# Weight transfers of four steps into a ring of four slots, in place of two steps into a ring of eight

## The chip, the cores and the metric

The kernel runs as one program on all 8 cores of one Trainium2 chip; each core has its own inputs and computes its own part of the tokens and of the recurrent state. A core has TensorE (PE), VectorE (DVE), ScalarE (ACT), GpSimd (POOL) and SyncE (SP), and 16 DMA engines that move data between HBM and SBUF. SP issues the weight transfers. The metric is the device time in microseconds of the slowest core, from one launch.

## What is computed

One step of a decoder layer, in f32, for a prompt of 272 tokens (16 of them meta tokens) and for 8 running sequences of 8 new tokens. Cut to what matters:

```python
xn = rmsnorm(x, g_mix)
z = xn @ w_in + b_in            # w_in: 2048 x 11272 (q, k, v, gates, o, u, c, b, ga, gb)
h, state = mlstm_fn(q, k, v, ig, lf)          # recurrent state C, n, m of 4 heads
h_a = sigmoid(zo) * h
y_b = zb * conv(zc * zu)
merged = sigmoid(zga) * (h_a @ p_a) + sigmoid(zgb) * (y_b @ p_b)
x = x + merged @ w_o            # 2048 x 2048
u = relu(rmsnorm(x, g_ffn) @ w_up)            # 2048 x 8192
x = x + (u * u) @ w_down        # 8192 x 2048
```

Outputs are the normed rows of prompt and samples, and the new recurrent and convolution states.

## The kernel before

Each core owns 42 token rows (2 rows of halo, 32 of the prompt, 8 of one running sequence). They fit one matmul as its stationary side, so all weights of the layer are streamed through every core once, as the moving side. The stream is cut into 498 **steps**; a step is a weight block of 128 rows by 1024 columns of f32, 512 KB. Steps belong to **strips** (`STRIPS`: q, u, k00 to k31, c, b, o, ga, gb, pb, v, pa, wo0, wo1, up0 to up7, dn0 to dn3), and `STEPS` gives their order: q is steps 0 to 15, the state's own block stands at steps 168 and 169 (`in_c_own`, from another tensor), wo0 and wo1 are 210 to 241, up0 to up7 242 to 369, dn0 to dn3 370 to 497.

Precision is kept by splitting: for step g ScalarE writes the rounded high part (`w_high`, line 573), VectorE subtracts it from the raw block (`w_low`, line 827), and PE multiplies both with the activations, which are split in high and low parts too (84 columns for 42 tokens; four matmuls of 512 columns a step, in `weights`, lines 1226 and on). PE adds 1 to `step_used` when a step is done. `w_high` has four buffers (`WR = 4`), so ScalarE splits step t + 4 after the work of step t beside it.

The raw blocks lie in a ring, `raw[P, RING, CHUNK, SW]`, with `CHUNK = 2` steps in a slot and `RING = 8` slots; `w_low` has the same shape. SP runs `load(n)` for each chunk in turn: it waits until the chunk that held the slot has been used up (`step_used`, or `native_used` for a slot of the keys' and values' weights) and issues one DMA. A chunk has one semaphore; ScalarE waits for it at the chunk's first step. The last three chunks are issued as two DMAs each, with a semaphore for each step. After chunks 4, 5 and 6 SP also issues the three pieces of `x_all` (all tokens, 1 MB, 1 MB and 640 KB), which ScalarE squares beside steps 8, 11 and 14 (`sum_squares`).

The keys and values of all tokens for one head are a side product, over 16 blocks of 128 features. Their weights (`in_kv_w`) aren't split; they come in `NKV = 8` chunks of two blocks (384 KB) that take a ring slot each, and PE multiplies them straight from `raw` (`keys_values(k)`), one block ahead of a step, two steps in succession, every 12 steps from step 242 on (`KV_AT`). The last is at step `KV_END = 327`. ScalarE copies the result (`kv_tok`: `k_tok`, `v_tok`) beside step `KV_END + 1`, and GpSimd then makes 8 copies masked by sequence (`v_by_sequence`, line 517), which stand in its program ahead of the `u_sq` of strip up`VALUES_AFTER`, here up5. For each up strip, PE folds it three steps after its end, ScalarE applies relu (`u_relu`, line 718) four steps after it, GpSimd squares (`u_sq`, line 523), and ScalarE waits for that and writes `u_high_low` (line 724) five steps after the end. `states` runs from step `C0 = KV_END + 14`. All engines run their programs in the order written; every wait is on a semaphore, and what stands behind a waiting instruction on its engine waits too.

Of the kernel before, what the change touches and what calls it, by code (L numbers as in the profile page):

```python
# [38 lines left out]
SW = 1024  # L39
SB = SW // P  # L40
HALF = SW // 2
DB = DK // P
# [4 lines left out]
KVW = DK + DH  # L47
# [26 lines left out]
ID = {n: i for i, n in enumerate(NAMES)}  # L74
# [29 lines left out]
STEPS = stream_order()  # L104
NSTEP = len(STEPS)
# [12 lines left out]
PLACE_BEFORE, FBANK_BEFORE = before(PLACE), before(FBANK)  # L118
CHUNK = 2

# [26 lines left out]
for _g in range(0, NSTEP, CHUNK):  # L147
    if _g in UNSPLIT:
        CHUNKS.append(UNSPLIT[_g])
    CHUNKS.append(("w", _g // CHUNK))  # L150
CHUNK_OF = {c: n for n, c in enumerate(CHUNKS)}
LAST = 3
RING = 8
WR = 4
# [15 lines left out]
def build(nc, w_stream, c_own, kv_w, x_own, x_all, vecs, gate_w, gate_b, m0, kv_b, c_state, consts, rconsts,  # L170
          y_out, cp_out, cs_out, m_out, z_out):
    with ExitStack() as ctx:
        def sem(name):
            return ctx.enter_context(nc.semaphore(name))
# [5 lines left out]
        with ExitStack() as gen:  # L180
            raw = tile("raw", [P, RING, CHUNK, SW], stack=gen)
# [103 lines left out]

        landed = [sem(f"chunk_landed{s}") for s in range(RING)]
        last_landed = [sem(f"second_step_landed{c}") for c in range(LAST)]
        high_done, low_done, step_used = sem("high_done"), sem("low_done"), sem("step_used")
# [57 lines left out]

        X_ALL_AFTER = [4, 5, 6]
        Y_PARTS = [(0, KD // 2), (KD // 2, KD)]
# [5 lines left out]
        def _(sp):  # L354
            def load(n):
                kind, c = CHUNKS[n]
                if n >= RING:

                    old, o = CHUNKS[n - RING]
# [5 lines left out]
                if n >= len(CHUNKS) - LAST:  # L365

                    for k in range(CHUNK):
                        sp.dma_start(raw[:, n % RING, k], w_stream[c - 1][:, SW * k:SW * (k + 1)]) \
                          .then_inc(last_landed[n - len(CHUNKS)] if k == CHUNK - 1 else landed[n % RING], 16)
                elif kind == "w":  # L370
                    src = c_own if c == STATE_CHUNK else w_stream[c - (c > STATE_CHUNK)]
                    sp.dma_start(to, src).then_inc(landed[n % RING], 16)  # L372
                else:
                    sp.dma_start(to[:, 0:KVK * KVW], kv_w[c]).then_inc(landed[n % RING], 16)

# [165 lines left out]
        def _(act):  # L541
# [17 lines left out]
            def split(g):  # L559
                n = CHUNK_OF[("w", g // CHUNK)]  # L560
                if g % CHUNK == 0:
                    act.wait_ge(landed[n % RING], 16 * (n // RING + 1))
                elif n >= len(CHUNKS) - LAST:
                    act.wait_ge(last_landed[n - len(CHUNKS)], 16)
                if g >= WR:
                    act.wait_ge(step_used, g - WR + 1)
                if g == NSTEP - 1:

                    for b in range(2):
                        c = slice(HALF * b, HALF * (b + 1))  # L570
                        a.activation(wh[:, g % WR, c], raw[:, n % RING, g % CHUNK, c], ACT.Copy).then_inc(high_done, 1)
                else:
                    a.activation(wh[:, g % WR], raw[:, n % RING, g % CHUNK], ACT.Copy).then_inc(high_done, 1)  # L573

# [236 lines left out]
        def _(dve):  # L811
# [9 lines left out]
            def split(g):  # L821
                n = CHUNK_OF[("w", g // CHUNK)]
                parts = 2 if g == NSTEP - 1 else 1
                for b in range(parts):
                    c = slice(SW // parts * b, SW // parts * (b + 1))
                    dve.wait_ge(high_done, g + 1 + b)
                    v.tensor_tensor(wl[:, n % RING, g % CHUNK, c], raw[:, n % RING, g % CHUNK, c], wh[:, g % WR, c].bitcast(F32),  # L827
                                    ALU.subtract).then_inc(low_done, 1)
# [395 lines left out]
        def _(pe):  # L1224
# [29 lines left out]
            def weights(g):  # L1254
                i, k = STEPS[g]
                name, last = NAMES[i], STRIPS[i][4] - 1
                low = wl[:, CHUNK_OF[("w", g // CHUNK)] % RING, g % CHUNK]
                if k == 0 and PLACE_BEFORE[i] is not None:
# [89 lines left out]

            def unsplit_chunk(kind, c):
                n = CHUNK_OF[(kind, c)]  # L1350
                pe.wait_ge(landed[n % RING], 16 * (n // RING + 1))
                return raw[:, n % RING].rearrange("p c n -> p (c n)")

            def keys_values(k):

                c, kk = divmod(k, KVK)
                if k == 0:
                    pe.wait_ge(s_yg, YB)
                    pe.wait_ge(posted, ID["wo0"] + 1)
                w = unsplit_chunk("kv", c)[:, KVW * kk:KVW * (kk + 1)]  # L1360
                for n, (k0, nk) in enumerate(KEYS):
# [285 lines left out]
```

## Time and profile before

| | |
|---|---|
| time, median of 3 runs | 837.5 us (829.35, 837.5, 843.54) |
| time of the profiled execution | 829.91 us |
| span of the slowest core (core 6) in it | 828.1 us |
| spans of the other cores | 817.4 to 823.7 us |
| busy, core 6: PE / DVE / ACT / POOL | 712.3 / 660.6 / 564.9 / 89.4 us |
| moved by DMA, core 6 | 271.31 MB, mean 328 GB/s |
| weight transfers of 1024 KB (SP) | 245, median 16.7 us from issue to landing |
| transfers of the keys' and values' weights, 384 KB | 8, median 13.3 us |

Busy shares of the engines are averages over stretches with different limits. A landing time holds the time that a transfer spends behind those issued earlier on its queue. Rows of the trace name a line of the kernel, the engine, the operation and its tiles, and in brackets the idle time before it and what ended that.

### The profile page before, as it was taken

The numbers are of one execution on the slowest core, as the hardware profiler recorded it, in microseconds if no ns is written. First come the engines' busy times: TensorE is split into PE (matmuls) and PEld (weight loads), VectorE is DVE, ScalarE is ACT, GpSimd is POOL, SyncE is SP. The second block draws the span as 40 slices with busy tenths as digits, with TensorE's granted clock in tenths as the row PEclk, the third lists the DMA queues.
The fourth block names the chain that finished last, engine by engine and source line by source line (L and its number), as shares of the span: only waits on it lengthen the run. The fifth ranks groups of instructions, "written<-read, shape, count | busy, mean of one in ns | idle before, by whom it ended". The sixth has DMA issues, their size and how long they took to land.

```text
span 828.1 us, 12144 instructions; the slowest of 8 cores (817.4 to 828.1 us)
## 1 busy us (share of the span) xinstructions
PE 712.3 (86%) x3178; PEld 436.8 (53%) x3178; DVE 660.6 (80%) x683; ACT 564.9 (68%) x630; POOL 89.4 (11%) x85
## 2 busy tenths in 40 slices
PE   3688999998998999798889989889977787787786
PEld 1344766654665788464455545545534333353575
DVE  2669798888778999999787777778877777887876
ACT  4578686776776778477666666668756666676664
POOL 1001004000000131300000101117121000000000
PEclk9979699997898999799999999999999999999998
DMA  8999999999899899999999999999999999999993
GB/s 271 316 350 346 337 336 327 342 346 344 276 303 344 281 335 343 345 339 332 343 344 339 331 341 347 337 330 343 342 316 334 336 347 341 339 337 340 343 331 134
DMA packets 39181, 271.31 MB, mean 328 GB/s; under 512 B 4481, under 2 KB 5025, under 8 KB 6998
## 3 DMA queue, kind: packets, MB, share of 16 engines
q1 hardware_dynamic: 38168, 267.70, 95.6%
q0 software_dynamic: 480, 2.35, 0.8%
q10 hardware_dynamic: 472, 0.51, 0.3%
q8 instruction: 32, 0.52, 0.3%
q14 instruction: 29, 0.24, 0.1%
HBM read 268.98 MB, written 1.55 MB: 327 GB/s over the span
## 4 chain that ended last, share of the span: by engine, by line
PE 40%; DMA 36%; DVE 9%; ACT 6%; issue 6%; POOL 2%; SPq 1%; DVEq 0%; ACTq 0%; POOLq 0%
PE ps L1226 39%; DMA raw<-in_w_stream 34%; DVE w_low L827 7%; ACT w_high L573 5%; POOL v_by_sequence L517 2%; DMA raw<-in_kv_w 2%; PE ps L1337 1%; SPq L372 0%; ACT x_all_T L607 0%; SPq L382 0%; POOL merged L494 0%; DVE x_T L1072 0%; DVE z_c L1045 0%; ACT L676 0%; PE ps L1415 0%
## 5 line engine op out<-in xcount | busy, mean ns | idle before, releaser
L827 DVE TENSOR_TENSOR w_low<-raw,w_high 128x1024 fp32r<-128x1024 f32 x499 | 603.7, 1248 | 145.2 <-ACT w_high L573 140.1
L573 ACT ACTIVATE w_high<-raw 128x1024 fp32r<-128x1024 f32 x497 | 501.7, 1050 | 206.0 <-DMA raw<-in_w_stream 111.6
L1226 PE MATMUL ps<-w_high,x_own_high_low 128*84 128x512 f32 x544 | 194.7, 441 | 20.6 <-ACT w_high L573 19.3
L1226 PE MATMUL ps<-w_low,x_own_high_low 128*84 128x512 f32 x544 | 185.1, 423 | 22.2 <-DVE w_low L827 20.9
L1226 PEld LDWEIGHTS ps<-w_low,x_own_high_low 128*84 128x84 f32 x544 | 80.9, 162 | 95.7 <-issue 69.9
L1226 PEld LDWEIGHTS ps<-w_high,x_own_high_low 128*84 128x84 f32 x544 | 80.4, 162 | 74.2 <-issue 51.5
L1226 PE MATMUL ps<-w_low,u_high_low 128*84 128x512 f32 (+1 forms) x320 | 87.1, 369 | 31.9 <-DVE w_low L827 31.4
L1226 PE MATMUL ps<-w_high,u_high_low 128*84 128x512 f32 (+1 forms) x320 | 85.4, 364 | 5.5 <-ACT w_high L573 5.2
L1226 PEld LDWEIGHTS ps<-w_low,u_high_low 128*84 128x84 f32 x320 | 41.6, 153 | 72.7 <-issue 70.7
L1226 PEld LDWEIGHTS ps<-consts,strip_rows 84*128 84x128 f32 (+1 forms) x544 | 70.1, 202 | 4.8 <-issue 1.0
L1226 PE MATMUL ps<-consts,strip_rows 84*128 84x42 f32 (+1 forms) x544 | 68.1, 288 | 0.2 <-ACT strip_rows L590 0.2
L1226 PEld LDWEIGHTS ps<-w_high,u_high_low 128*84 128x84 f32 x320 | 44.6, 153 | 29.6 <-issue 19.0
L1226 PE MATMUL ps<-raw,x_all_T 128*128 128x384 f32 (+1 forms) x96 | 35.5, 508 | 0.4 <-DMA raw<-in_kv_w 0.4
L523 POOL TENSOR_TENSOR u_sq<-u_relu 128x336 f32<-128x336 f32 x8 | 12.4, 1549 | 159.5 <-ACT u_relu L718 159.5
L1226 PE MATMUL ps<-w_low,merged_high_low 128*84 128x512 f32 x64 | 21.0, 409 | 6.4 <-DVE w_low L827 6.2
L1226 PEld LDWEIGHTS ps<-raw,x_all_T 128*128 128x128 f32 (+1 forms) x96 | 18.0, 189 | 13.3 <-issue 5.9
L466 POOL TENSOR_TENSOR y_T_high_low<-y_g,y_T_high_low 128x480 fp32r<-128x480 f32 (+1 forms) x6 | 13.0, 2164 | 109.4 <-ACT y_T_high_low L668 109.4
L1226 PE MATMUL ps<-w_high,merged_high_low 128*84 128x512 f32 x64 | 20.2, 397 | 0.4 <-ACT w_high L573 0.3
L537 POOL TENSOR_TENSOR x_g<-x_T,vecs 128x336 f32<-128x336 f32 (+2 forms) x3 | 1.5, 514 | 169.8 <-DVE x_T L1072 169.8
L517 POOL TENSOR_SCALAR v_by_sequence<-v_tok,consts 80x129 f32<-80x129 f32 x8 | 18.6, 2344 | 6.2 <-ACT v_tok L643 6.2
L1226 PEld LDWEIGHTS ps<-w_low,merged_high_low 128*84 128x84 f32 x64 | 7.7, 151 | 18.5 <-issue 17.4
L1226 PE MATMUL ps<-w_low,h_a_high_low 128*84 128x512 f32 x32 | 11.5, 445 | 3.7 <-DVE w_low L827 3.7
(263 smaller groups left out, 442.0 us busy)
## 6 DMA issues: line engine op xcount, KB each, us to landing
raw<-in_w_stream SPq DMA_DIRECT2D x245, 1024.0 KB, 16.7
raw<-in_kv_w SPq DMA_DIRECT2D x8, 384.0 KB, 13.3
raw<-in_w_stream SPq DMA_DIRECT2D x6, 512.0 KB, 18.8
x_tok<-in_x_all SPq DMA_DIRECT2D x2, 1024.0 KB, 25.2
C_state<-in_c_state POOLq DMA_DIRECT2D x1, 1032.0 KB, 12.7
c_sample_out<-C_state POOLq DMA_DIRECT2D x1, 1032.0 KB, 13.1
raw<-in_c_own SPq DMA_DIRECT2D x1, 1024.0 KB, 9.0
x_tok<-in_x_all SPq DMA_DIRECT2D x1, 640.0 KB, 33.4
```

What stands on the lines that cost most here:

```text
L466: g.tensor_tensor(yT_hl[:, 3 * b:3 * b + nb, :, NQ:Q2], yg[:, b % 2, 0:nb], yT_hl[:, 3 * b:3 * b + nb, :, 0:NQ].bitcast(F32), ALU.subtract ...
L517: g.tensor_scalar(vblk[:, i], vtok[0:nk, 2], con[0:nk, K_GRP + i:K_GRP + i + 1], None, ALU.mult).then_inc(s_vb, 1)
L523: g.tensor_tensor(u2[:, s % 2], ur[:, s % 2], ur[:, s % 2], ALU.mult).then_inc(s_u2, 1)
L537: g.tensor_tensor(xg[:, k], xT[:, k], per_block(vec[:, V_FIN + k0:V_FIN + k0 + nk], nk, NT), ALU.mult) \
L573: a.activation(wh[:, g % WR], raw[:, n % RING, g % CHUNK], ACT.Copy).then_inc(high_done, 1)
L827: v.tensor_tensor(wl[:, n % RING, g % CHUNK, c], raw[:, n % RING, g % CHUNK, c], wh[:, g % WR, c].bitcast(F32), ALU.subtract).then_inc(low ...
L1226: return nc.tensor.matmul(out, lhsT, rhs, start=start, stop=stop, skip_group_check=True)
L1337: ins = pe.transpose(M[b % 2][:, P * k:P * k + nk], xtok[0:nk, n, P * (4 * q + k):P * (4 * q + k + 1)], ident[0:nk, 0:nk])
```

## The change

A slot of the ring holds four steps, and the ring has four slots: the same 16 steps of SBUF. A full weight transfer is 2 MB, with 16 KB from each of 128 rows, in place of 1 MB and 8 KB. `w_stream` is laid out in HBM so that a chunk is contiguous. A list `chunks()` is built by step: chunks of four, one of two for the state's own block, and one chunk each for four groups of keys' and values' weights (768 KB, four blocks). The first chunk is issued as four transfers of one step, the last six steps also one by one (`SINGLE`, `step_landed`); in the chunk of steps 490 to 493 the first two go together. The pieces of `x_all` follow chunks 2, 3 and 4. `KV_EVERY` is 24 and `KVK` 4, so `KV_END` becomes 317, `C0` 331, and `VALUES_AFTER` 4.

```diff
-CHUNK = 2
+CHUNK = 4
-NKV = 8
+NKV = 4
 KVK = KD // NKV
-KV_EVERY = 12
+KV_EVERY = 24
 LEAD = 2
-UNSPLIT = {g + LEAD: ("kv", c) for c, g in enumerate(KV_AT)}
-STATE_CHUNK = START[ID["v"]] // CHUNK
-CHUNKS = []
...
-LAST = 3
-RING = 8
+OWN_AT = START[ID["v"]]
+def chunks():
+    out, g, kv = [], 0, 0
+    while g < NSTEP:
+        while kv < NKV and KV_AT[kv] + LEAD < g + CHUNK:
+            out.append(("kv", kv, 0))
+            kv += 1
+        end = OWN_AT if g < OWN_AT else OWN_AT + DB if g == OWN_AT else NSTEP
+        n = min(CHUNK, end - g)
+        out.append(("own" if g == OWN_AT else "w", g, n))
+        g += n
+    return out
+SINGLE = [g for g in [*range(CHUNK), *range(NSTEP - 6, NSTEP)] if CHUNK_OF[g][1] > 0]
+RING = 4
...
-        X_ALL_AFTER = [4, 5, 6]
+        X_ALL_AFTER = [2, 3, 4]
...
-                    if old == "w":
-                        sp.wait_ge(step_used, CHUNK * (o + 1))
+                    old, o, used = CHUNKS[n - RING]
+                    if old != "kv":
+                        sp.wait_ge(step_used, o + used)
...
+                    first = [g for g in range(g0, g0 + size + 1) if g == g0 + size or g in SINGLE][0] - g0
+                    sp.dma_start(to[:, 0:SW * first], src[:, 0:SW * first]).then_inc(landed[n % RING], 16)
+                    for k in range(first, size):
+                        sp.dma_start(raw[:, n % RING, k], src[:, SW * k:SW * (k + 1)]).then_inc(step_landed[g0 + k], 16)
```

SP at the program's start, before: `raw` is the ring, 128x2048 is a chunk of two steps, and the wait for a used slot first stands ahead of the ninth chunk.

```order
L376 DMA x_own<-in_x_own 42x2048
L372 DMA raw<-in_w_stream 128x2048 x5
L382 DMA x_tok<-in_x_all 128x2048
L372 DMA raw<-in_w_stream 128x2048
L382 DMA x_tok<-in_x_all 128x2048
L372 DMA raw<-in_w_stream 128x2048
L382 DMA x_tok<-in_x_all 80x2048
L372 DMA raw<-in_w_stream 128x2048 x77
```

SP at the same place, after: 128x1024 is one step, 128x4096 a chunk of four.

```order
L389 DMA x_own<-in_x_own 42x2048
L381 DMA raw<-in_w_stream 128x1024
L383 DMA raw<-in_w_stream 128x1024 x3
L381 DMA raw<-in_w_stream 128x4096 x2
L395 DMA x_tok<-in_x_all 128x2048
L381 DMA raw<-in_w_stream 128x4096
L395 DMA x_tok<-in_x_all 128x2048
L381 DMA raw<-in_w_stream 128x4096
L395 DMA x_tok<-in_x_all 80x2048
```

The three pieces of `x_all` have moved behind 12, 16 and 20 steps of weights, from behind 10, 12 and 14; the third now stands behind the first chunk that waits for a used slot.

PE at the first group of keys and values (step 242), before: `raw,x_all_T` is `keys_values`, `w_high` and `w_low` with `x_own_high_low` are the steps of up0.

```order
L1226 MATMUL ps<-raw,x_all_T 128x384 x2
L1226 MATMUL ps<-raw,x_all_T 80x384
L1226 MATMUL ps<-w_high,x_own_high_low 84x512 x2
L1226 MATMUL ps<-w_low,x_own_high_low 84x512 x2
L1226 MATMUL ps<-raw,x_all_T 128x384 x2
L1226 MATMUL ps<-raw,x_all_T 80x384
L1226 MATMUL ps<-w_high,x_own_high_low 84x512 x2
L1226 MATMUL ps<-w_low,x_own_high_low 84x512 x2
L1226 MATMUL ps<-w_high,x_own_high_low 84x512 x2
L1226 MATMUL ps<-w_low,x_own_high_low 84x512 x2
```

PE at the same place, after, from the group's second block on.

```order
L1239 MATMUL ps<-raw,x_all_T 128x384 x2
L1239 MATMUL ps<-raw,x_all_T 80x384
L1239 MATMUL ps<-w_high,x_own_high_low 84x512 x2
L1239 MATMUL ps<-w_low,x_own_high_low 84x512 x2
L1239 MATMUL ps<-raw,x_all_T 128x384 x2
L1239 MATMUL ps<-raw,x_all_T 80x384
L1239 MATMUL ps<-w_high,x_own_high_low 84x512 x2
L1239 MATMUL ps<-w_low,x_own_high_low 84x512 x2
L1239 MATMUL ps<-consts,strip_rows 128x42 x8
L1239 MATMUL ps<-raw,x_all_T 128x384 x2
L1239 MATMUL ps<-raw,x_all_T 80x384
```

Four blocks now stand in four successive steps, and the next group comes 24 steps after this one's start instead of 12.

ScalarE around the copies of keys and values (`k_tok`, `v_tok`), before: `w_high` is the split of a step, `u_high_low` the instruction that waits for GpSimd's `u_sq`.

```order
L642 ACTIVATE k_tok<-ps,wk_cols 128x256
L643 ACTIVATE v_tok<-ps 128x128
L642 ACTIVATE k_tok<-ps,wk_cols 80x256
L643 ACTIVATE v_tok<-ps 80x128
L573 ACTIVATE w_high<-raw 128x1024 x9
L588 ACTIVATE strip_rows<-ps,r_cols 84x512
L573 ACTIVATE w_high<-raw 128x1024 x4
L718 ACTIVATE u_relu<-ps 128x336
L573 ACTIVATE w_high<-raw 128x1024
L724 ACTIVATE u_high_low<-u_sq 128x8x42
```

ScalarE at the same copies, after.

```order
L655 ACTIVATE k_tok<-ps,wk_cols 128x256
L656 ACTIVATE v_tok<-ps 128x128
L655 ACTIVATE k_tok<-ps,wk_cols 80x256
L656 ACTIVATE v_tok<-ps 80x128
L586 ACTIVATE w_high<-raw 128x1024 x3
L601 ACTIVATE strip_rows<-ps,r_cols 84x512
L586 ACTIVATE w_high<-raw 128x1024 x4
L731 ACTIVATE u_relu<-ps 128x336
L586 ACTIVATE w_high<-raw 128x1024
L737 ACTIVATE u_high_low<-u_sq 128x8x42
```

Between the copies and the instruction that waits for `u_sq` there are 8 splits in place of 14; it is strip up4's, and GpSimd's 8 `v_by_sequence` now stand ahead of that strip's `u_sq`.

## Rows read from the trace of the kernel before

**Rows 1.** Busy time by stretch, core 6; engine (xinstructions), granted clock, DMA share, GB/s.

```profile
core 6: us, PE busy (x) PEld busy (x) DVE busy (x) ACT busy (x) POOL busy (x), PEclk, DMA share, GB/s
...
80.00:200.00 120.00, 114.83 (x550) 74.55 (x550) 102.73 (x104) 87.33 (x106) 10.48 (x14) 0.92 1.00 338
200.00:245.00 45.00, 43.58 (x191) 26.40 (x191) 37.04 (x58) 31.83 (x38) 0.56 (x1) 0.86 0.92 309
245.00:290.00 45.00, 41.95 (x202) 29.12 (x201) 38.21 (x57) 31.43 (x35) 2.21 (x1) 0.92 0.91 301
...
400.00:540.00 140.00, 126.28 (x521) 73.96 (x520) 107.63 (x101) 94.79 (x106) 13.46 (x12) 0.99 1.00 340
...
606.00:800.00 194.00, 151.50 (x610) 81.64 (x609) 148.49 (x129) 127.54 (x133) 6.00 (x8) 0.97 1.00 337
```

**Rows 2.** Waits, core 6, 80 to 200, then 606 to 805: us, times, longest.

```profile
ACT w_high L573 <- PE ps L1226: 25.3, 23, 3.9
...
ACT w_high L573 <- DMA raw<-in_w_stream: 56.2, 51, 3.1
```

**Rows 3.** Weight transfers' landing, core 6: 245 to 290, 340-400, 400-480, 480-540, 540-600.

```profile
DMA to landing us min/median/max: 5.5/8.5/11.2
...
DMA to landing us min/median/max: 10.5/14.9/18.9
...
DMA to landing us min/median/max: 12.2/17.0/18.9
...
DMA to landing us min/median/max: 15.9/17.7/19.0
...
DMA to landing us min/median/max: 9.1/17.1/23.2
```

**Rows 4.** DMA view, core 6, 640 to 780 us: packets; queue's packets, MB, share.

```profile
DMA packets 6543, 47.68 MB, mean 341 GB/s; under 512 B 727, under 2 KB 727, under 8 KB 727
...
q1 hardware_dynamic: 6534, 47.57, 99.5%
```

**Rows 5.** The same, 395 to 540 us.

```profile
DMA packets 7380, 49.20 MB, mean 339 GB/s; under 512 B 820, under 2 KB 820, under 8 KB 1716
...
q1 hardware_dynamic: 7370, 49.07, 99.3%
```

**Rows 6.** Busy time by stretch: two of core 0, then one of core 1.

```profile
780.00:790.00 10.00, 9.71 (x62) 8.96 (x62) 7.89 (x7) 6.38 (x7) 0.00 (x0) 0.83 1.00 340
...
803.00:806.00 3.00, 2.41 (x18) 2.12 (x18) 3.00 (x5) 2.70 (x4) 0.00 (x0) 1.00 0.96 389
...
803.00:806.00 3.00, 3.00 (x23) 2.63 (x21) 3.00 (x3) 2.61 (x4) 0.00 (x0) 1.00 0.07 27
```

**Rows 7.** Page, costliest groups: VectorE's split; busy us, mean ns of one.

```profile
L827 DVE TENSOR_TENSOR w_low<-raw,w_high 128x1024 fp32r<-128x1024 f32 x499 | 603.7, 1248 | 145.2 <-ACT w_high L573 140.1
```

**Rows 8.** Timeline, start, ScalarE: start us, us, instruction, idle before.

```profile
37.89 2.00 ACT L573 ACTIVATE w_high<-raw 128x1024 fp32r<-128x1024 f32 x2 [3.90 <-DMA raw<-in_w_stream]
...
45.75 2.94 ACT L573 ACTIVATE w_high<-raw 128x1024 fp32r<-128x1024 f32 x3
...
48.59 1.89 ACT L607 ACTIVATE x_all_T<-x_tok 80x2048 f32<-80x2048 f32 x1
```

**Rows 9.** Timeline, core 6: one keys' and values' block; then the masked copies.

```profile
411.39 2.10 PE L1226 MATMUL ps<-raw,x_all_T 128*128 128x384 f32 x6
413.02 0.92 PE L1226 MATMUL ps<-w_high,x_own_high_low 128*84 128x512 f32 x2
...
562.78 0.27 ACT L643 ACTIVATE v_tok<-ps 80x128 f32<-80x128 f32 x1
...
563.24 18.64 POOL L517 TENSOR_SCALAR v_by_sequence<-v_tok,consts 80x129 f32<-80x129 f32 x8 [6.15 <-ACT v_tok L643]
...
582.68 0.49 ACT L724 ACTIVATE u_high_low<-u_sq 128x336 fp32r<-128x336 f32 x1 [3.17 <-POOL u_sq L523]
```

**Rows 10.** Timeline, end, ScalarE.

```profile
804.70 2.01 ACT L573 ACTIVATE w_high<-raw 128x1024 fp32r<-128x1024 f32 x2 [1.38 <-DMA raw<-in_w_stream]
```

More of the change, by code:

```diff
@@ L143 @@
 LEAD = 2
-UNSPLIT = {g + LEAD: ("kv", c) for c, g in enumerate(KV_AT)}
-STATE_CHUNK = START[ID["v"]] // CHUNK
-CHUNKS = []
[L147 to L151, printed above, removed]
-LAST = 3
-RING = 8
+OWN_AT = START[ID["v"]]
[10 more added lines that the diff above has]
+    return out
+CHUNKS = chunks()
+CHUNK_OF = {g: (n, g - g0) for n, (kind, g0, size) in enumerate(CHUNKS) if kind != "kv" for g in range(g0, g0 + size)}
+KV_CHUNK = [n for n, c in enumerate(CHUNKS) if c[0] == "kv"]
+SINGLE = [g for g in [*range(CHUNK), *range(NSTEP - 6, NSTEP)] if CHUNK_OF[g][1] > 0]
+RING = 4
 WR = 4
@@ L286, in build @@
         landed = [sem(f"chunk_landed{s}") for s in range(RING)]
-        last_landed = [sem(f"second_step_landed{c}") for c in range(LAST)]
+        step_landed = {g: sem(f"step_landed{g}") for g in SINGLE}
         high_done, low_done, step_used = sem("high_done"), sem("low_done"), sem("step_used")
@@ L355, in load @@
             def load(n):
-                kind, c = CHUNKS[n]
+                kind, g0, size = CHUNKS[n]
                 if n >= RING:
-                    old, o = CHUNKS[n - RING]
-                    if old == "w":
-                        sp.wait_ge(step_used, CHUNK * (o + 1))
+                    old, o, used = CHUNKS[n - RING]
+                    if old != "kv":
+                        sp.wait_ge(step_used, o + used)
                     else:
@@ L364, in load @@
                 to = raw[:, n % RING].rearrange("p c n -> p (c n)")
[L365 to L372, printed above, removed]
+                if kind == "w":
+                    row = g0 - (DB if g0 > OWN_AT else 0)
+                    src = w_stream[row * P:(row + size) * P, :].rearrange("(p c) n -> p (c n)", p=P)
+                    first = [g for g in range(g0, g0 + size + 1) if g == g0 + size or g in SINGLE][0] - g0
+                    sp.dma_start(to[:, 0:SW * first], src[:, 0:SW * first]).then_inc(landed[n % RING], 16)
+                    for k in range(first, size):
+                        sp.dma_start(raw[:, n % RING, k], src[:, SW * k:SW * (k + 1)]).then_inc(step_landed[g0 + k], 16)
+                elif kind == "own":
+                    sp.dma_start(to[:, 0:SW * size], c_own).then_inc(landed[n % RING], 16)
                 else:
-                    sp.dma_start(to[:, 0:KVK * KVW], kv_w[c]).then_inc(landed[n % RING], 16)
+                    sp.dma_start(to[:, 0:KVK * KVW], kv_w[g0]).then_inc(landed[n % RING], 16)
             sp.dma_start(xown[:], x_own).then_inc(s_xown, 16)
@@ L559, in split @@
             def split(g):
-                n = CHUNK_OF[("w", g // CHUNK)]
-                if g % CHUNK == 0:
+                n, j = CHUNK_OF[g]
+                if j == 0:
                     act.wait_ge(landed[n % RING], 16 * (n // RING + 1))
-                elif n >= len(CHUNKS) - LAST:
-                    act.wait_ge(last_landed[n - len(CHUNKS)], 16)
+                elif g in SINGLE:
+                    act.wait_ge(step_landed[g], 16)
                 if g >= WR:
@@ L821, in split @@
             def split(g):
[L822 removed]
+                n, j = CHUNK_OF[g]
                 parts = 2 if g == NSTEP - 1 else 1
@@ L1347, in gates, with unsplit_chunk @@
                     ins.then_inc(s_gp, 1)
-            def unsplit_chunk(kind, c):
-                n = CHUNK_OF[(kind, c)]
+            def unsplit_chunk(c):
+                n = KV_CHUNK[c]
                 pe.wait_ge(landed[n % RING], 16 * (n // RING + 1))
@@ L1564 @@
                "w_o": np.asarray(w_o)[0], "w_up": np.asarray(w_up)[0], "w_down": np.asarray(w_down)[0]}
-    w_stream = np.empty((NSTEP // CHUNK - 1, P, CHUNK, SW), np.float32)
-    own = START[ID["v"]], START[ID["v"]] + DB
-    for g, (i, k) in enumerate(STEPS[0:own[0]] + STEPS[own[1]:]):
+    w_stream = np.empty(((NSTEP - DB) * P, SW), np.float32)
+    for g, (i, k) in enumerate(STEPS):
+        n, j = CHUNK_OF[g]
+        kind, g0, size = CHUNKS[n]
+        if kind == "own":
+            continue
+        row = g0 - (DB if g0 > OWN_AT else 0)
+        block = w_stream[row * P:(row + size) * P].reshape(P, size, SW)[:, j]
         name, w, r0, c0, _ = STRIPS[i]
@@ L1575 @@
                 r1 = r0 + P * (n * k + b)
-                w_stream[g // CHUNK, :, g % CHUNK, c * b:c * (b + 1)] = weights[w][r1:r1 + P, c0:c0 + c]
+                block[:, c * b:c * (b + 1)] = weights[w][r1:r1 + P, c0:c0 + c]
         else:
-            w_stream[g // CHUNK, :, g % CHUNK] = weights[w][r0 + P * k:r0 + P * (k + 1), c0:c0 + SW]
-    w_stream = w_stream.reshape(NSTEP // CHUNK - 1, P, CHUNK * SW)
+            block[:] = weights[w][r0 + P * k:r0 + P * (k + 1), c0:c0 + SW]
     prompt = np.concatenate([np.asarray(meta_tokens), np.asarray(x_prompt)[0]], axis=0)
```

11 lines of the change are left out of this document (6 added, 5 removed).

## The prediction

> **What bounds the kernel now.** I read the busy time by stretch first, on core 6, the slowest of the eight. The DMA engines are fully busy at 337 to 340 GB/s from 80 to 200 us and from 400 to 800 us; only between 200 and 290 us does their share fall, to 0.92 and 0.91, and the pace to 309 and 301 GB/s [rows 1]. So nearly the whole run is paced by the weight stream, and one stretch is not.
>
> Second, the waits. ScalarE, the first engine that touches a landed weight, waits 56.2 us for DMA between 606 and 805 us [rows 2]. Between 80 and 200 us its wait is for PE instead, 25.3 us [rows 2], and PE is busy 114.8 of 120 us there [rows 1]. From about 50 to 340 us the compute engines therefore set their own pace, and the ring of landed weights decides whether the DMA queue stays fed.
>
> Third, the time from issue to landing of the weight transfers, which shows how much is queued ahead of a new one. A 1 MB transfer takes 1.05 MB / 0.339 = 3.1 us by itself. The least landing time is 5.5 us, and it falls in the stretch where the DMA engines idle [rows 3]; I take 5.5 us as the floor, 3.1 of its own plus 2.4 us of start and finish. What lies above the floor is spare: by how much a slot may come free late before the queue runs dry. The least spare is 0 from 245 to 290 us, 10.5 - 5.5 = 5.0 from 340 to 400, 6.7 from 400 to 480, 10.4 from 480 to 540, and 3.6 from 540 to 600 us [rows 3].
>
> **The change, part by part.** A step is 0.524 MB, 1.55 us of the stream at 339 GB/s.
>
> *Transfer size and row length.* The bytes stay, the packets halve. From 640 to 780 us the queue has 6543 - 727 = 5816 packets of 8 KB, and 0.995 x 16 engines x 140 us / 5816 = 383 ns for one [rows 4]. From 395 to 540 us there are 7380 - 1716 = 5664 of them and 1716 - 820 = 896 of 3 KB (the keys' and values' weights): 0.993 x 16 x 145 us less 5664 x 383 ns leaves 150 ns for a 3 KB packet [rows 5]. A line through both has 10 ns per packet and 46.6 ns per KB. If that 10 ns were all won back, 5 of 383 ns per 8 KB, the stream would lose 1.3% of some 760 us, or 10 us. But core 0 runs at 340 GB/s while core 1 streams, and at 389 from 803 to 806 us, when core 1 has nearly stopped, at 27 [rows 6], and that with the last six steps' rows of 4 KB. So it is the neighbour and not the packet that holds the pace at 339. I take 0, the end nearest to these rows, with bounds of a 10 us gain and, on the other side, the pace drop of the rivals.
>
> The Trainium skill says the same of sharing (HBM Reference, Specifications): the two cores of a domain share its bandwidth, about 358 GB/s for each. The trace agrees in kind, 339 against 389. An estimate from that page's figure: if longer rows reached 358, the sum below would be some 40 us lower.
>
> *Ring of four slots, same 16 steps.* A slot comes free two steps later than before and then asks for twice the bytes. Where compute paces (200 to 290 us) this takes two steps of lead, 2 x 1.55 = 3.1 us; spare is 0 there, so all of it is paid. Where DMA paces, a slot also comes free later after its landing, since four steps and not two stand before its release: two more of VectorE's, at about 1.2 us [rows 7], so spare falls by 3.1 + 2.4 = 5.5 us. The slot that takes in_c_own holds two steps only and costs another 3.1 us of lead near 280 to 300 us, but spare is already 3 to 5 us again there, so I add nothing for it.
>
> *The order at the start.* The x_all pieces go out after 12, 16 and 20 steps of weights, in place of 10, 12 and 14, the third behind the wait for step 3. ScalarE squares piece 1 before it splits step 15 and piece 2 before step 18. Before, steps 12 and 13 are split at 37.89, 15 to 17 at 45.75 to 48.69, and piece 2 is squared from 48.59 us [rows 8]. After, the chunk of steps 12 to 15 has one x_all piece less and two steps more ahead, so it lands at the same 37.9; piece 1 lands 3.1 later (41.0) and is squared by 43.0; the chunk of 16 to 19 lands at 47.2; steps 16 and 17 take to 49.2; piece 2 lands at 49.1 and is squared by 51.2 in place of 50.5. Cost 0.8 us, bounds 0 and 3. No DMA wait follows until 340 us, so it is carried to the stretch with spare 0. Ring and start together: 3.9 us.
>
> *Keys and values in four groups of four steps.* One step's product holds PE 1.63 us (411.39 to 413.02) [rows 9]. A group of four is 2 x 1.63 = 3.3 us longer than one of two, and its slot is short of 1.31 MB in place of 0.66 MB, 1.9 us of queue. Spare so falls by 5.5 + 3.3 + 1.9 = 10.7 us at a group. By that rule the group at 411 us is 4.0 us short (6.7 there), the two that follow 0.3 each (10.4), the last 7.1 (3.6): 11.7 in all. Followed from one group's landing, with nothing late beside it, the slot of the keys comes free 2.4 us before the queue ends, which is just the start and finish time: no loss. I take 6 us, between 0 and 11.7.
>
> *GpSimd's v_by_sequence one strip earlier.* It stands ahead of strip up4's u_sq in place of up5's. It takes 18.64 us [rows 9]. Before, 14 steps pass between v_tok and the point where ScalarE wants u_sq, and ScalarE waits 3.17 us for it, until 582.68 [rows 9]; that point is reached at 579.5, so 16.7 us, 1.2 a step. After, 8 steps pass, 9.6 us, and the wait is 3.2 + 7.1 = 10.3 us. All of ScalarE's splits stand behind it, then VectorE, then PE. It hides behind the spare that is back by then: the median landing time of that stretch is 17.1 us [rows 3], and 17.1 - 5.5 - 5.5 leaves 6 us of the 7.1. I count nothing further; its bound is 7 us.
>
> *The end.* Six single steps as before, but the transfer ahead of the last joint one has four steps. From its landing VectorE has 12 steps at 1.2 us, 15.4 us with ScalarE's first, while the last landing comes after 8 x 1.55 = 12.4 us; before, pairs land and are split as they come (804.70) [rows 10]. Cost 1 us, bounds 0 and 2.
>
> *Sum.* 0 + 3.9 + 6 + 0 + 1 = 10.9 us. The profiled execution took 829.91 us (span 828.1), so 841 us. The median of the runs shown is 837.5, with 829.35 and 843.54 around it; an execution like the median's would put the sum at 848, which the range takes in.
>
> **Rivals.** *Nothing is lost:* spare covers all groups and the floor was paid by core 6's luck alone (its granted clock is 0.86 from 200 to 245 us [rows 1]); then 830 to 833. For it: the hand-followed group. Against: spare 0 in rows 3.
>
> *Rows of 16 KB are faster:* the 10 us are won, 831 with the losses. Against: rows 6. A pace 3% higher over the 700 us of full stretches would take 21 us off the sum, 820; no row shows one while both cores stream.
>
> *The ring of four runs dry* (the one that ends slower): at every group all 11.7 us are paid and the 7.1 us wait of ScalarE falls on an empty queue: 829.9 + 3.9 + 18.8 + 1 = 854. It decides when groups and wait together cost over 11.7 us, since 16.6 us is 2%. For it: the spare of 3.6 us after the last group; against: in 480 to 540 us 10.4 were left.
>
> *The pace drops:* all 16 engines then read at steps twice as wide. If 338 fell to the 309 GB/s of 200 to 245 us [rows 1], 700 us would become 766, about 900 in all. For it speaks only that no row shows 16 KB rows; against, that rows of 3 and of 8 KB ran near one price per byte, 50 and 47 ns per KB [rows 4, 5].
> The Trainium skill (DMA: Bandwidth & Descriptors, Latency and other measured facts) tells of copies of 16 KB rows that lose half their rate at large power-of-two row pitches, and that contiguous tiles avoid it. No run shown here bears on it.
>
> **Numbers.** The forecast (835 to 846) 0.42; nothing lost 0.16; a small gain by rows 0.14; a large one 0.05; ring dry (846 to 860) 0.17; pace drop 0.06. The range 824 to 858 leaves out the large gain, the pace drop and the tail of the dry ring. A 2% change, about what a measurement of this kernel can tell, is 16.6 us: faster 0.05, same 0.68, slower 0.27 (dry ring, pace drop and the forecast's upper edge).
>
> **What would show it.** Pace 337 to 341 GB/s from 606 to 800 us: the packet term is right; 345 or more, wrong. A DMA share under 0.88 from 200 to 290 us: the ring term. Short dips of the DMA share near 410 and 560 us, landing times near 6.2 + 2.4 us there: the groups. A single wait of ScalarE for u_sq of about 10 us: the v_by_sequence step. If the share stays 1.00 throughout, the spare was misread.

## The result and the profile after

The changed kernel took 854.29 us (median of 4 runs), the kernel before 833.42 us (4 runs of its own). The ratio is 1.033 [1.0265, 1.0392]: slower by 3.3%. The profiled execution took 854.75 us with a span of 851.9 us, against 829.91 and 828.1 us before. (Ratios here leave disturbed runs out, so they differ a little from the quotient of two medians.)

The page of the changed kernel: span, packets, ScalarE's split of a landed weight (line number up by 13), and the weight transfers with their size and median time to landing.

```profile
span 851.9 us, 11778 instructions; the slowest of 8 cores (829.6 to 851.9 us)
...
DMA packets 21466, 271.28 MB, mean 318 GB/s; under 512 B 2513, under 2 KB 3057, under 8 KB 5030
...
L586 ACT ACTIVATE w_high<-raw 128x1024 fp32r<-128x1024 f32 x497 | 496.0, 1049 | 230.2 <-DMA raw<-in_w_stream 138.0
...
raw<-in_w_stream SPq DMA_DIRECT2D x121, 2048.0 KB, 14.5
```

Busy time by stretch of core 4, the slowest; the column before the last is the DMA share, the last GB/s.

```profile
80.00:200.00 120.00, 116.10 (x558) 74.88 (x556) 103.29 (x103) 88.77 (x107) 9.66 (x13) 0.93 0.96 324
200.00:245.00 45.00, 41.75 (x171) 24.40 (x172) 36.51 (x59) 32.80 (x40) 2.01 (x2) 0.85 0.89 314
245.00:290.00 45.00, 41.91 (x208) 29.31 (x207) 38.05 (x57) 29.66 (x33) 2.21 (x1) 0.92 0.88 308
...
400.00:480.00 80.00, 68.61 (x259) 37.64 (x258) 56.44 (x58) 47.07 (x53) 4.83 (x5) 0.94 0.85 296
480.00:540.00 60.00, 52.06 (x201) 29.31 (x200) 41.17 (x35) 35.67 (x41) 6.68 (x5) 0.94 0.88 301
...
606.00:800.00 194.00, 154.74 (x579) 79.03 (x577) 151.13 (x136) 127.32 (x136) 11.87 (x9) 0.97 0.99 339
```

Beside [rows 1], the last stretch is as it was; 400 to 540 us, full before, has lost about a seventh of its DMA time (shares of 0.85 and 0.88). The means of the eight cores, from the same view with wider stretches, say where the stream went. Its loss in us is the stretch times (1 - GB/s after / GB/s before):

| stretch, us | share before | after | GB/s before | after | stream lost, us |
|---|---|---|---|---|---|
| 80 to 200 | .998 | .992 | 340.0 | 337.2 | 1.0 |
| 200 to 290 | .974 | .907 | 327.6 | 314.1 | 3.7 |
| 400 to 560 | 1.000 | .901 | 338.9 | 313.1 | 12.2 |
| 660 to 780 | 1.000 | .999 | 340.4 | 341.6 | -0.4 |

With 0.5 us each from 14 to 80 and from 560 to 640 us this is 17.5 us. The spans of the eight cores grew by 18.0 us in the mean (822.2 to 840.2), the slowest by 23.8; the 5.8 us between the two are a wider spread among the cores.

The mechanism is plain at the first group of keys and values. Core 4 in stretches of 4 us; then the timeline of PE at the same place (start us, us).

```profile
424.00:428.00 4.00, 4.00 (x15) 2.28 (x14) 4.00 (x6) 2.92 (x4) 0.00 (x0) 1.00 1.02 434
428.00:432.00 4.00, 4.00 (x25) 3.15 (x24) 3.35 (x4) 1.48 (x2) 0.00 (x0) 1.00 0.19 80
432.00:436.00 4.00, 4.00 (x17) 2.42 (x16) 0.98 (x2) 1.76 (x3) 0.93 (x2) 1.00 0.23 61
436.00:440.00 4.00, 3.72 (x16) 1.96 (x14) 3.90 (x4) 3.84 (x5) 1.34 (x1) 1.00 0.98 340
```

```profile
419.81 2.10 PE L1239 MATMUL ps<-raw,x_all_T 128*128 128x384 f32 x6
...
429.33 1.88 PE L1239 MATMUL ps<-consts,strip_rows 84*128 84x42 f32 x16
431.03 2.18 PE L1239 MATMUL ps<-raw,x_all_T 128*128 128x384 f32 x6
432.76 0.92 PE L1239 MATMUL ps<-w_high,x_own_high_low 128*84 128x512 f32 x2
```

The DMA issues of the weight stream on core 4 from 414 to 421 and from 433 to 440 us. Between 421 and 433 us there is none.

```profile
L381 SPq DMA_DIRECT2D raw<-in_w_stream x2: 328/328/328, 414.3 to 420.0; - x2
...
DMA to landing us min/median/max: 11.1/11.6/12.0
...
L381 SPq DMA_DIRECT2D raw<-in_w_stream x3: 327/328/328, 433.3 to 437.9; - x3
```

From the start of the group's first product (419.8 us) to the end of its fourth (433.2) PE takes 13.4 us, with three weight steps and the fold of a strip (the row with x16) between the products. All that time the group holds two of the four slots, the keys' and the chunk's. SyncE issues at 414.3 and 420.0 us and then has no slot until 433.3; by the rows above the two transfers of 2 MB keep the queue busy to about 428 us, and the DMA engines stand at a share of 0.19 and 0.23 for 8 us.

### The profile page after: what moved, and what is told of

It is laid out like the page before. It is cut to its first block, busy times and chain, and to the rows that moved or that the text cites. A ratio compares the mean times of both kernels' runs of the same rounds, so it can differ in the third digit from the quotient of the medians.

```text
span 851.9 us, 11778 instructions; the slowest of 8 cores (829.6 to 851.9 us)
## 1 busy us (share of the span) xinstructions
PE 723.4 (85%) x3178; PEld 445.5 (52%) x3178; DVE 657.1 (77%) x683; ACT 559.6 (66%) x630; POOL 87.3 (10%) x85
## 4 chain that ended last, share of the span: by engine, by line
PE 41%; DMA 36%; DVE 9%; ACT 5%; issue 5%; POOL 2%; DVEq 0%; ACTq 0%; SPq 0%; POOLq 0%
PE ps L1239 40%; DMA raw<-in_w_stream 32%; DVE w_low L840 8%; ACT w_high L586 5%; DMA x_tok<-in_x_all 4%; POOL v_by_sequence L530 1%; DMA vecs<-in_vecs 1%; PE ps L1351 1%; POOL u_sq L536 0%; ACT x_all_T L620 0%; POOL h_a_high_low L494 0%; DVE strip_rows L854 0%; ACT L689 0%; DVE x_all_T L905 0%; POOL merged L507 0%
## 5 line engine op out<-in xcount | busy, mean ns | idle before, releaser
L586 ACT ACTIVATE w_high<-raw 128x1024 fp32r<-128x1024 f32 x497 | 496.0, 1049 | 230.2 <-DMA raw<-in_w_stream 138.0
L1239 PE MATMUL ps<-w_high,x_own_high_low 128*84 128x512 f32 x544 | 199.2, 450 | 32.7 <-ACT w_high L586 30.2
L1239 PE MATMUL ps<-w_low,x_own_high_low 128*84 128x512 f32 x544 | 191.0, 435 | 20.3 <-DVE w_low L840 19.4
L1239 PEld LDWEIGHTS ps<-w_low,x_own_high_low 128*84 128x84 f32 x544 | 84.1, 167 | 95.1 <-issue 70.0
L1239 PEld LDWEIGHTS ps<-w_high,x_own_high_low 128*84 128x84 f32 x544 | 83.2, 167 | 89.7 <-issue 67.6
L530 POOL TENSOR_SCALAR v_by_sequence<-v_tok,consts 80x129 f32<-80x129 f32 x8 | 13.5, 1706 | 17.6 <-ACT v_tok L656 17.6
L1239 PE MATMUL ps<-w_high,h_a_high_low 128*84 128x512 f32 x32 | 11.0, 428 | 4.7 <-POOL h_a_high_low L494 4.7
```

Source lines behind the costliest of these rows:

```text
L530: g.tensor_scalar(vblk[:, i], vtok[0:nk, 2], con[0:nk, K_GRP + i:K_GRP + i + 1], None, ALU.mult).then_inc(s_vb, 1)
L586: a.activation(wh[:, g % WR], raw[:, n % RING, j], ACT.Copy).then_inc(high_done, 1)
L1239: return nc.tensor.matmul(out, lhsT, rhs, start=start, stop=stop, skip_group_check=True)
```

## The experiments

Three theories stood at first. A: a slot of four steps held by a group of keys and values starves the ring. B: the longer group on PE costs by itself. C: the larger transfer costs, by its pace or because ScalarE must wait until all four steps have landed.

Twelve kernels were run, each beside the kernel before on the same chip. Shares and pace are means of the eight cores of each one's profiled execution; the shares of the kernel before are those of the table above. The kernel before took 834.2, 833.1 and 828.1 us on the three chips of these runs, so small differences in pace from one row to another may be the chip's.

| kernel | ratio to before | share 200 to 290 | share 400 to 560 | GB/s 660 to 780 |
|---|---|---|---|---|
| changed | 1.033 [1.0265, 1.0392] | .907 | .901 | 341.6 |
| e1 keys' weights out of its ring | 1.015 [1.0059, 1.0242] | .919 | .998 | 341.4 |
| e2 before, groups of four | 1.000 [0.9957, 1.0043] | .970 | 1.000 | 339.2 |
| e3 changed, groups of two | 1.0172 [1.0131, 1.0212] | .930 | .985 | 341.2 |
| e4 changed, two transfers a chunk | 1.0103 [1.0053, 1.0153] | .970 | .976 | 338.2 |
| e5 = e1 and e4 | 1.0075 [1.0047, 1.0104] | .956 | 1.000 | 339.4 |
| e6 before, ring of seven | 1.001 [0.9987, 1.0034] | .985 | .994 | 339.8 |
| e7 before, single steps | 1.0352 [1.032, 1.0385] | .984 | 1.000 | 330.5 |
| e8 = e1, v_by_sequence one strip later | 1.0124 [1.0067, 1.0182] | .929 | .989 | 342.1 |
| e9 before, wait for four | 1.0079 [1.0048, 1.011] | .954 | .995 | 340.8 |
| e10 before, release by four | 1.0028 [1.0008, 1.0048] | .968 | .994 | 342.0 |
| e11 = e9 and e10 | 1.015 [1.0122, 1.0177] | .939 | .988 | 340.2 |
| e12 before, ring of six | 1.0133 [1.0093, 1.0172] | .965 | .984 | 340.5 |

**e1: the keys' and values' weights in a buffer of their own**, 768 KB, laid over a part of u_high_low that is written later; loaded at the same places of SyncE's order.

```diff
-CHUNKS = chunks()
+ORDER = chunks()
+CHUNKS = [c for c in ORDER if c[0] != "kv"]
...
+                if n in KV_BEFORE:
...
+                        sp.wait_ge(native_used, c)
+                    sp.dma_start(kvw, kv_w[c]).then_inc(kv_landed, 16)
                 load(n)
```

> The changed kernel with the keys' and values' weights in a buffer of their own (6 KB a row, laid over memory that is dead then) and not in a slot of the ring; groups of four steps, the order of all transfers and the ring of four slots stay. Theory A (held slots): the loss near 405 to 560 us comes from two of four slots being held side by side by one group (the keys' slot and the chunk under way), so that only two transfers are queued; without the keys' slot the DMA share there rises from 0.88 to 0.93 to at least 0.97, and the time falls by 12 to 18 us, to 1.010 to 1.018 of before. Theory B (the longer group on PE, four products in a row, is what starves the queue): shares stay at 0.93 or less, 1.025 or more of before. Theory C (the larger transfer itself, by pace or by landing later): no change, 1.03.

The ratio fell from 1.033 to 1.015 and 400 to 560 us filled up on every core. Core 4 at the group shown above, same work on PE, no dry queue:

```profile
424.00:428.00 4.00, 4.00 (x16) 2.31 (x15) 3.86 (x6) 2.22 (x3) 0.00 (x0) 1.00 1.04 348
428.00:432.00 4.00, 4.00 (x25) 3.04 (x24) 2.84 (x4) 1.06 (x1) 0.60 (x1) 1.00 1.01 332
```

So A holds for about 1.8% of the 3.3 (15 us; e1's interval leaves 0.9 to 2.7%). In the mean of the eight cores, instead of the slowest, the changed kernel is 2.2% over the kernel before and e1 0.8%: the 1.4% between them, 11 us, fits the 12.2 us of stream. What is left of the loss shows most at 200 to 290 us, .919, and some at 560 to 640 us, .980.

**e2: the kernel before with groups of four.**

```diff
-NKV = 8
+NKV = 4
...
-KV_EVERY = 12
+KV_EVERY = 24
```

> The kernel before, ring of eight slots of two steps, with the keys' and values' weights in four groups of four steps every 24, as in the changed kernel; v_by_sequence then stands ahead of strip up4's u_sq, too. Theory A: six other slots stay queued while a group runs, so nothing is lost: 0.995 to 1.005 of before, DMA share at 400 to 560 us 0.99 or more. Theory B: the longer group costs here too: 1.010 to 1.020, with dips of the DMA share at the four groups. Theory C: as A.

No loss, and 400 to 560 us full: B falls. A group of four that holds one slot of eight costs nothing.

**e3: the changed kernel with groups of two** (the same two lines the other way).

> The changed kernel with the keys' and values' weights in eight groups of two steps every 12, as before, each in a slot of the ring of four. Theory A: two of four slots are still held side by side, but for half as long, and the keys' slot holds 384 KB of 2 MB: smaller dips at eight places, share at 400 to 560 us 0.93 to 0.97, 1.015 to 1.028 of before. Theory B: groups as short as before, so the loss there is gone: 1.005 to 1.013, share 0.98 or more. Theory C: 1.03.

1.0172: a slot of four steps that is held only half as long, though twice as often, costs little over e1 (.985 from 400 to 560 us, more than the .93 to .97 that theory A gave). It takes both, the long hold and the large slot; each alone is free or nearly so.

**e4: each chunk of four steps as two transfers of two steps**, each with a semaphore of its own; the slots and their release stay.

```diff
-                    sp.dma_start(to[:, 0:SW * first], src[:, 0:SW * first]).then_inc(landed[n % RING], 16)
+                    half = CHUNK // 2 if first == CHUNK else first
+                    sp.dma_start(to[:, 0:SW * half], src[:, 0:SW * half]).then_inc(landed[n % RING], 16)
+                    if half < first:
+                        sp.dma_start(to[:, SW * half:SW * first], src[:, SW * half:SW * first]).then_inc(half_landed[n % RING], 16)
...
+                elif n in WHOLE and j == CHUNK // 2:
+                    act.wait_ge(half_landed[n % RING], 16 * sum(m % RING == n % RING for m in WHOLE if m <= n))
```

> The changed kernel with each chunk of four steps issued as two DMAs of two steps (8 KB from each row, rows 16 KB apart), each with its semaphore, so that the first half can be split when it has landed; a slot is still released after four steps. Theory A: the release is what counts: 1.025 to 1.035 of before, share at 400 to 560 us as in the changed kernel. Theory C: most of the loss goes, 1.015 or less. Pace of full stretches (660 to 780 us): 339 to 343 GB/s if the row's length does nothing, 1.5% or more lower than the changed kernel's 342 if rows of 16 KB had been faster.

This was more than theory A allowed: 1.0103 with the keys still in the ring, and both weak stretches recover. So C holds in its second half, the wait until all four steps have landed, and not in its first: the pace of 338.2 GB/s is 1.0% below the changed kernel's, between the two answers that the expectation named, and kernels with rows of 8 KB stand at 338.2 to 342.0 here. The reading, argued and not measured by itself, is that a queue that has run dry is worse when the first step behind the gap can be used only after four have landed. The least landing time of core 4 from 400 to 480 us was 9.3 us in the changed kernel, where [rows 3] have 12.2 with a queue that never ran dry and 5.5 as the least of all for half the bytes.

Weight transfers' landing in the changed kernel, core 4, 400 to 480 us:

```profile
DMA to landing us min/median/max: 9.3/13.1/19.0
```

**e5: e1 and e4 together.**

> The two edits of the first runs together: keys' and values' weights in a buffer of their own, and each chunk of four steps loaded in two transfers of two steps, each waited for by itself; slots are still released four steps at a time. Theory 'two separate causes' (a slot held by a group of keys and values at 400 to 560 us, and the landing of four steps at once wherever the queue is short, at 200 to 290 us): the ratio to the kernel before falls to 1.000 to 1.006, 400 to 560 us stands at 1.00 on every core, 200 to 290 us at .95 to .98. Rival 'one cause, cured by either edit': no better than the better of the two alone, 1.010 to 1.015. Rival 'release four steps at a time costs by itself': 1.008 to 1.012, with 200 to 290 us still under .94.

1.0075 is below either alone, though both their intervals overlap its own; it is the shares that tell the two causes apart. e1 leaves .919 at 200 to 290 us, e4 leaves .976 at 400 to 560 us, and e5 has .956 and 1.000. The two overlap: e1 gives back 1.8%, e4 2.3%, both together 2.5%. e5 does not reach the kernel before, nor the 1.000 to 1.006 that two causes alone would have left; the rest, some 6 us, was taken apart from the other side.

**e6 and e12: the kernel before with seven and with six slots** of two steps (RING = 8 becomes 7, then 6).

> The kernel before with seven slots of two steps in place of eight: two steps less lead, nothing else. The prediction's own term for a shallower ring was 3.1 us for the same loss of about two steps of lead in the queue, which is a ratio of 1.004, lost at 200 to 290 us. Theory 'depth in the ring decides, not the size of a transfer': over 1.008, with 200 to 290 us down to .94 or less and 400 to 560 us under .97, as in the changed kernel. Theory 'landing and release in pieces of four decide': 1.000 to 1.005, with 400 to 560 us at 1.00.

> The kernel before with six slots of two steps: four steps less lead, as much as one slot of the changed ring. A ring of seven measured 1.001. Theory 'a slot of four steps that is held is the first cause because the lead that is left is too short': 1.005 to 1.015, with 200 to 290 us under .95 and 400 to 560 us, where one more slot is held by keys' and values' weights, at .95 to .99. Rival 'lead is not the matter': 1.000 to 1.004.

Two steps less cost nothing that is measured, four cost 1.3%, and it shows a little on every stretch from 80 to 640 us (.989, .965, .984, .985) rather than at one; 200 to 290 us did not fall under the .95 that was expected. The price of lead is not even: the first two steps are spare, the next two are not.

**e9, e10, e11: landing and release by four, put into the kernel before.** Transfers of 1 MB, ring of eight, keys and values as before. e9 has the first hunk, e10 the second, e11 both.

```diff
                     act.wait_ge(landed[n % RING], 16 * (n // RING + 1))
+                    if g % 4 == 0 and 4 <= g < NSTEP - 8:
+                        m = CHUNK_OF[("w", g // CHUNK + 1)]
+                        act.wait_ge(landed[m % RING], 16 * (m // RING + 1))
...
-                        sp.wait_ge(step_used, CHUNK * (o + 1))
+                        sp.wait_ge(step_used, CHUNK * ((o | 1) + 1))
```

> The kernel before, where ScalarE starts on a group of four steps only when both of its transfers of two steps have landed; transfers, ring of eight, release and the weights of keys and values as before. Theory 'landing in pieces of four is the second cause': ratio 1.005 to 1.012, and 200 to 290 us falls from .974 to .91 to .95. Rival 'landing costs nothing where slots are released two steps at a time': .998 to 1.003, with 200 to 290 us at .97.

> The kernel before, where SyncE refills a slot only when the whole group of four steps it belongs to has been used; landing as before. It takes away up to two steps of lead, as the ring of seven did at 1.001. Theory 'release by itself costs nothing': .999 to 1.004, with 200 to 290 us at .96 to .98. Rival 'release is the rest that is left when both causes are cured' (1.0075): 1.005 to 1.010.

> Both at once: ScalarE waits for groups of four steps and SyncE refills by groups of four, with the transfers and the keys' and values' slots of the kernel before. If landing and release add up: the sum of the two alone. If each costs only through the other (the queue runs dry while SyncE waits, and then the whole group has to land): more than their sum, 1.012 to 1.018, with 200 to 290 us at .90 to .93, as in the changed kernel with the keys' and values' weights out of its ring (1.015).

Waiting for four costs 0.8%, releasing by four 0.3%, both 1.5%; that is above their sum of 1.1%, but the intervals allow a plain sum. 1.015 is also e1's ratio, reached with rows of 8 KB and no larger transfer at all. In size it is close to the ring of six, as if the two habits together took about four steps of lead; the stretches differ (.939 against .965 at 200 to 290 us), so this is a comparison and not a proof. So waiting and releasing by four are enough to cost what the change costs beside the held slots, with no change in how its DMA moves bytes.

**e7: the kernel before with single steps**, each chunk as two transfers of one step with rows of 4 KB. It was to win lead by landing in finer pieces.

```diff
-                    sp.dma_start(to, src).then_inc(landed[n % RING], 16)
+                    for k in range(CHUNK):
+                        sp.dma_start(raw[:, n % RING, k], src[:, SW * k:SW * (k + 1)]).then_inc((landed, half_landed)[k][n % RING], 16)
...
+                else:
+                    act.wait_ge(half_landed[n % RING], 16 * sum(m % RING == n % RING and c[0] == "w" for m, c in enumerate(CHUNKS[:n + 1])))
```

> The kernel before with each chunk of two steps loaded as two transfers of one step (rows of 4 KB), each waited for by itself; ring and release as before. Theory 'landing in larger pieces costs lead': finer pieces give some of it back where the queue is short, so 200 to 290 us rises above the .974 of the kernel before and the ratio is .993 to 1.000. Theory 'larger rows carry more': pace at 660 to 780 us falls below 338 GB/s and the ratio is over 1.005.

The first theory missed and the second came true: 1.035, with the share at .98 to 1.00 everywhere. The pace fell, to 330.5 GB/s at the end and to 300 from 14 to 80 us (337.6 before). DMA view of core 4, 660 to 780 us, e7 first and the changed kernel second (packets; queue's packets, MB, share):

```profile
DMA packets 10884, 39.69 MB, mean 331 GB/s; under 512 B 1209, under 2 KB 1209, under 8 KB 10877
...
q1 hardware_dynamic: 10877, 39.60, 100.3%
```

```profile
DMA packets 2819, 41.08 MB, mean 342 GB/s; under 512 B 310, under 2 KB 310, under 8 KB 310
...
q1 hardware_dynamic: 2813, 41.01, 99.0%
```

1.003 x 16 x 120 us over 10884 - 1209 packets is 199 ns for 4 KB; 0.990 x 16 x 120 us over 2819 - 310 is 758 ns for 16 KB. The line that the prediction drew through [rows 4, 5], 10 ns a packet and 46.6 ns a KB, gives 196 and 756.

**e8: e1 with v_by_sequence one strip later again**, ahead of up5's u_sq as in the kernel before (VALUES_AFTER one higher).

> Keys' and values' weights in a buffer of their own, and the values put into order of sequence one strip of the up-projection later in GpSimd's order, so that the first squares of the up-projection no longer stand behind them. Theory 'ScalarE's wait for those squares (5.2 us in the changed kernel) still costs something': 560 to 640 us rises from .96 to 1.00 to 1.00 on all cores and the ratio is 1.009 to 1.012 where the buffer alone gave 1.015. Rival 'hidden': 1.013 to 1.017, and the shares do not move.

1.0124 against 1.015 with wide intervals, and 560 to 640 us at .986 against .980: it can't be told from nothing.

## Why the prediction was wrong

The forecast was 841 us, "same"; it came to 854 and slower. The rival that came true is the ring of four that runs dry, given 0.17 and 854 us. That its number fits so well is luck: 7.1 of its 18.8 us are a wait for u_sq that no run shows as a cost, while the wait for four landed steps and the spread among the cores are not in it. Of the slowest core's 23.8 us, 12.2 are stream lost from 400 to 560 us, some 5 are stream lost elsewhere, and 5.8 are the spread, for which the prediction had no term.

**Keys and values in four groups (6 us, bounds 0 and 11.7): the step that failed.** 400 to 560 us lost 12.2 us of stream, and taking the keys out of the ring gave 1.8%, 15 us. The rule by spare gave 11.7, but its total is near only by luck, since it put 4.0, 0.3, 0.3 and 7.1 us at the four groups. Core 4 of the changed kernel in stretches of 20 us:

```profile
420.00:440.00 20.00, 19.05 (x80) 11.38 (x78) 14.39 (x14) 13.41 (x16) 2.27 (x2) 1.00 0.68 248
...
460.00:480.00 20.00, 17.85 (x67) 10.11 (x66) 11.79 (x11) 9.07 (x11) 0.75 (x1) 0.91 0.72 269
480.00:500.00 20.00, 17.11 (x74) 9.72 (x73) 14.48 (x13) 14.12 (x17) 4.42 (x3) 0.98 0.88 292
...
520.00:540.00 20.00, 17.84 (x73) 10.62 (x72) 12.65 (x11) 10.64 (x13) 2.26 (x2) 0.92 0.75 248
...
560.00:580.00 20.00, 19.91 (x80) 12.19 (x79) 13.20 (x14) 13.44 (x18) 8.66 (x4) 0.91 0.93 308
```

The DMA engines idle for 6.4 us at the first group, 8.0 at the second (two rows), 5.0 at the third and 1.4 at the last, so the rule put the most where the least was lost and next to nothing at the second group, where the most was. Spare read from the landing times of the kernel before did not say where this ring runs dry. (Its working also gave the second group the spare of 10.4; that group starts at 449.2 us in the kernel before, in the stretch with 6.7.)

The choice of 6 in place of 11.7 went with following one group, by which the slot comes free 2.4 us before the queue ends. The working shown counts 3.3 us more of products on PE for a group. The trace shows 13.4 us for the group, with the weight steps and a strip's fold (1.88 us) between the products, and two of four slots held all that time, so that only two transfers could be queued. And the queue's end was not the only loss: after it the whole 2 MB must land before ScalarE has a step, which fits that e4 helps in this stretch too.

**Ring and start (3.9 us): the lead was priced by release alone.** Two steps for the release, 3.1 us, stand against e10's 0.28% (2.3 us), which agrees. That four steps must have landed before the first is split was not priced at all; e9 puts it at 0.8% (6.5 us), and with the release at 1.5% (12 us). From 200 to 290 us, where the term was to be paid, the changed kernel lost 3.7 us of stream; that this meets the 3.9 is partly luck, since by the same working e10's release loses 1.3 us there and e9's wait for four 2.3. The DMA share of 200 to 290 us fell to .907 in the mean, not under the .88 that the prediction named; the lowest core, core 5, had .88. "Spare 0" in [rows 3] did not mean that every step of lead there is paid for, as the ring of seven shows.

The start went as told, but later: timeline of ScalarE, core 4, at step 16.

```profile
49.22 2.00 ACT L586 ACTIVATE w_high<-raw 128x1024 fp32r<-128x1024 f32 x2 [5.60 <-DMA raw<-in_w_stream]
```

47.2 us was predicted. Before, the split at 45.75 us is step 15's [rows 8] and step 16's follows about 1 us behind, so the chunk came 2.5 us late there. By the prediction's own measure, the end of piece 2's squaring, it is 54.04 us on this core, against 51.2 predicted and 50.48 before: 3.6 us and not 0.8, over its bound of 3. How much of it reaches the end wasn't tried; the stream lost 0.5 us from 14 to 80 us.

**Transfer size and row length (0, bound a gain of 10 us): right in size, half right in its reason.** The pace at the end rose from 340.4 to 341.6 GB/s, 0.35%, or 2.7 us on 760; that is inside the spread of the kernels with rows of 8 KB (338.2 to 342.0), so no gain is shown. 345 was to be the sign of an error. The line of packet prices holds at 4 and at 16 KB. But from 4 to 8 KB rows the pace does follow the packet, 330.5 to 340.4, so "the neighbour and not the packet" holds only from 8 KB up. The Trainium skill (SBUF — State Buffer, The DMA setup-cost knee) tells the reader to coalesce into the largest single transfer, with 341 GB/s at 1 MiB and 395 at 4 MiB. Here, with both cores of a pair streaming and several transfers queued, twice the size brought 1.2 GB/s at most, and the ring's lead decided.

**v_by_sequence (0, bound 7 us): hidden with eight slots, not settled with four.** Timeline of GpSimd and ScalarE, core 4:

```profile
571.34 13.54 POOL L530 TENSOR_SCALAR v_by_sequence<-v_tok,consts 80x129 f32<-80x129 f32 x8 [17.57 <-ACT v_tok L656]
```

```profile
585.69 0.49 ACT L737 ACTIVATE u_high_low<-u_sq 128x336 fp32r<-128x336 f32 x1 [5.25 <-POOL u_sq L536]
```

The wait was 5.25 us, not 10.3, since the copies took 13.54 us and not 18.64; that was core 6's time, and core 4's was 12.57 in the kernel before. e2 has the same order and the same wait (5.25 us on core 4) and stands at 1.000, so with a ring of eight it costs nothing that is measured. e8 does not settle what it costs in the ring of four.

**The end (1 us)** was not tried by itself. **The pace drop** (0.06) did not come: 16 KB rows from contiguous memory ran at 341.6 GB/s.

**What stays open.** e5 has release by four and the other edits cured, and yet stands at 1.0075 where e10 has 1.0028; the intervals just overlap. The start order, v_by_sequence and the tail are left in e5 and could make the 4 us between them. How much of the loss at the groups is the held slot and how much the wait for four landed steps behind the gap was not separated. No version tried was faster than the kernel before; e2 and e6 equal it.

## What to carry to other kernels

Count a ring by the steps that are free to be in flight at its worst moment, not by its bytes: a slot is lost from the first use of its content to the last, so large slots that something else holds for long are lost whole, and a consumer that waits for a transfer's semaphore can start only when its last byte is there. Once the packet rows are long enough that the queue runs at its full pace (8 KB here), larger transfers buy next to nothing and take lead at both ends, at landing and at release. Landing times of the kernel as it was did not show how much lead a changed ring could lose, and where. Measure how much is spare by taking slots away from the kernel as it is: one slot of two steps was free here, two cost 1.3%.

## What was not expected of the hardware

Rows of 4 KB in transfers of 512 KB cost 2.9% of the pace of a full queue (330.5 against 340.4 GB/s) and more at the start (300 against 337.6).

A gap on one core is partly given to its neighbour. Core 5 in the same stretches of 4 us as core 4 above:

```profile
424.00:428.00 4.00, 4.00 (x20) 2.64 (x20) 1.64 (x2) 0.41 (x2) 0.75 (x1) 1.00 0.26 57
428.00:432.00 4.00, 3.87 (x17) 2.27 (x15) 2.91 (x3) 4.00 (x6) 1.50 (x1) 1.00 0.82 324
432.00:436.00 4.00, 2.21 (x9) 1.16 (x10) 3.90 (x6) 2.46 (x4) 0.00 (x0) 1.00 1.03 442
```

While core 5 moves 57 GB/s, core 4 moves 434, and 8 us later it is the other way round with 61 and 442. So a share of .901 from 400 to 560 us cost 7.6% of the bytes and not 10%, and a queue that still has transfers in it is emptied faster by the neighbour's gap. In every pair one core ended 11 to 18 us after the other (cores of the changed kernel, span and clock), where before no pair was over 4.4 us apart. Over all four executions of the changed kernel the cores of a pair end 12.4 us apart in the mean; with e1, without the gaps at the groups, 4.5 us, and in the kernel before beside it 3.4 (single pairs up to 12.4). So most of the spread goes with the gaps at the groups, though they are not alone in it (e11, which has no such gaps: 9.0); how it comes about was not tested.

```profile
core 4: 851.9 us, clock 0.927
core 5: 837.0 us, clock 0.949
core 6: 831.2 us, clock 0.950
core 7: 849.2 us, clock 0.940
```
